# Routing and experts without the unread identity products on PE

**Profiler page.** How to read it: one execution, slowest core, us unless ns; L and a number is a source line. 1 busy time by engine, 2 the same in 40 slices (tenths; PEclk the granted TensorE clock), 3 DMA queues, 4 the chain that set the end, 5 groups by cost and what they waited for, 6 DMA issues and landing times.

```text
span 1474.8 us, 21980 instructions
## 1 busy us (share of the span) xinstructions
PE 1428.3 (97%) x9255; PEld 714.5 (48%) x9255; DVE 508.6 (34%) x1009; ACT 207.9 (14%) x485; POOL 61.0 (4%) x104
## 2 busy tenths in 40 slices
PE   9999999999999999999999999999999999999897
PEld 7777788886576463333333333333333333333322
DVE  3675426646123142322332232233224223222313
ACT  4334222220132030000000000000000000000002
POOL 4010202400000000000000000000000000000000
PEclk9999999999999999999999999999999999999999
DMA  7233435107735949999999999999999999999994
GB/s 225 86 98 113 121 103 147 32 18 254 282 122 193 373 206 385 431 430 424 432 429 427 426 433 428 428 427 428 432 428 430 425 434 428 428 427 432 428 428 175
DMA packets 74689, 471.86 MB, mean 320 GB/s; under 512 B 14660, under 2 KB 48155, under 8 KB 58080
## 3 DMA queue, kind: packets, MB, share of 16 engines
q1 hardware_dynamic: 74592, 470.46, 78.1%
HBM read 463.40 MB, written 7.05 MB: 319 GB/s over the span
## 4 chain that ended last, share of the span: by engine, by line
PE 45%; DMA 18%; DVE 1%; ACT 0%; issue 0%; SPq 0%; DVEq 0%
PE ps L2800 20%; PE ps L2837 12%; DMA w<-in_w_e_dram 10%; PE ps L2585 3%; PE ps L2768 3%; DMA wb<-in_w_e_dram 3%; DMA wa<-in_w_e_dram 3%; DMA wd<-in_w_e_dram 3%; PE ps L2792 1%; PE ps L2823 1%; PE ps L2589 1%; PE ps L2762 1%; PE ps L2828 1%; PE ps L2737 0%; PE ps L2745 0%
## 5 line engine op out<-in xcount | busy, mean ns | idle before, releaser
L3018 DVE TENSOR_SCALAR kvb<-ps 128x512 f32<-128x512 f32 x32 | 22.1, 692 | 610.2 <-PE ps L2800 610.2
L2837 PE MATMUL ps<-w,kvb 128*64 128x512 f32 x640 | 143.1, 596 | 4.8 <-DMA w<-in_w_e_dram 4.8
L2800 PE MATMUL ps<-wa,kvb 128*64 128x512 f32 x480 | 106.2, 595 | 2.4 <-DMA wa<-in_w_e_dram 2.4
L2800 PE MATMUL ps<-wb,kvb 128*64 128x512 f32 x480 | 105.8, 593 | 0.8 <-DMA wb<-in_w_e_dram 0.8
L2800 PE MATMUL ps<-wc,kvb 128*64 128x512 f32 x448 | 100.8, 603 | 2.5 <-DMA wc<-in_w_e_dram 2.5
L2800 PE MATMUL ps<-wd,kvb 128*64 128x512 f32 x448 | 98.7, 593 | 0.8 <-DMA wd<-in_w_e_dram 0.8
L480 PE MATMUL ps<-yT,wkv 128*128 128x288 f32 x352 | 90.9, 416 | 0.8 <-DVE yT L907 0.8
L3002 DVE TENSOR_TENSOR x<-x,ps 128x1024 f32<-128x1024 f32 x66 | 79.9, 1216 | 32.7 <-PE ps L2768 32.6
L2969 ACT ACTIVATE kvb<-kvb 128x512 f32<-128x512 f32 x32 | 20.2, 630 | 497.4 <-DVE kvb L3018 497.4
L2837 PEld LDWEIGHTS ps<-w,kvb 128*64 128x64 f32 x640 | 43.6, 137 | 90.0 <-issue 79.5
L480 PEld LDWEIGHTS ps<-yT,wkv 128*128 128x128 f32 x352 | 67.3, 194 | 22.2 <-issue 3.2
(11 more groups left out here) (643 smaller groups left out, 1677.9 us busy)
## 6 DMA issues: line engine op xcount, KB each, us to landing
w<-in_w_e_dram SPq DMA_DIRECT2D x40, 2048.0 KB, 22.4
wb<-in_w_e_dram SPq DMA_DIRECT2D x15, 4096.0 KB, 29.7
wa<-in_w_e_dram SPq DMA_DIRECT2D x15, 4096.0 KB, 27.1
wc<-in_w_e_dram SPq DMA_DIRECT2D x14, 4096.0 KB, 27.3
wd<-in_w_e_dram SPq DMA_DIRECT2D x14, 4096.0 KB, 30.1
w<-in_w_e_dram SPq DMA_DIRECT2D x6, 4096.0 KB, 35.1
wa<-in_w_e_dram SPq DMA_DIRECT2D x6, 2048.0 KB, 29.9
wc<-in_w_e_dram SPq DMA_DIRECT2D x6, 2048.0 KB, 30.9
```

Of the source, the lines that this page charges most:

```text
L2800: ins = nc.tensor.matmul(ps[CAP * half:CAP * half + CAP, g, :], xe[:, h, c, :], wu[h][:, c, c0:c0 + 512], start=False, stop=(h == 1 and c ...
L2837: ins = nc.tensor.matmul(ps[CAP * half:CAP * half + CAP, 2, :], actT[:, c, h, :], wd[:, h, c, 512 * half:512 * half + 512], start=(h == 0 ...
L3018: nc.vector.tensor_scalar(hg[:, :], ps[:, 0, :], LIMIT, None, ALU.min).then_inc(hg_ok, 1)
```

**Starting point.**

| | us |
|---|---|
| median of 3 runs | 1476.82 |
| lowest and highest | 1475.42, 1480.05 |
| the profiled execution | 1476.53 |
| its span, first to last instruction | 1474.8 |
| PE busy in the span | 1428.3 |
| DVE busy | 508.6 |
| ACT busy | 207.9 |
| mean granted clock of PE over the span | 0.992 |

**Task.**

```python
logits = h @ router_w + router_b              # 288 tokens x 32 experts
top_v, top_i = lax.top_k(logits, 4)
gates = softmax(top_v)
# for every token and each of its 4 experts e:
hc = h @ w1[e] + b1[e]                        # 1024 -> 2048
hg = minimum(hc[:, :1024], 7.0)
hl = clip(hc[:, 1024:], -7.0, 7.0)
act = hg * sigmoid(1.702 * hg) * (hl + 1.0)
y += gate * (act @ w2[e] + b2[e])             # 1024 -> 1024
```

**Modification.** The function `idle_products` and its four calls are taken out. The waits and all other instructions keep their order on every engine.

```diff
--- before.py
+++ after.py
@@ -2855,19 +2855,13 @@
                                              start=True, stop=True).then_inc(rep_done, 1)
                     ins.then_inc(summed, 1)
 
-                    def idle_products(n):
-                        for _ in range(n):
-                            nc.tensor.matmul(ps[:, 3, 0:P], ident[:], ident[:], start=True, stop=True)
-
-                    idle_products(2)
+
                     turn_logits()
-                    idle_products(3)
                     pe.wait_ge(shifted, 1)
                     for j, r in enumerate(quarter):
                         ins = nc.tensor.matmul(ps[r, 5, 0:DX], ident[:NS, :NS], x[:NS, 2, DX * j:DX * j + DX], start=True,
                                                stop=True, tile_position=(0, NS * j))
                     ins.then_inc(spread, 1)
-                    idle_products(7)
                     pe.wait_ge(masked, 1)
                     for i in range(3):
                         for j in range(i):
@@ -2875,7 +2869,6 @@
                         lhs, n = (stri4.rearrange("p j t -> p (j t)"), NS) if i == 2 else (stri, P)
                         ins = nc.tensor.matmul(ps[:, i, 0:NE], lhs, mask[:n, i, :], start=(i == 0), stop=True)
                     ins.then_inc(ranked, 1)
-                    idle_products(6)
                     pe.wait_ge(sel_ok, 1)
                     pe.wait_ge(h_ok, 3)
                     for c in range(2):
```

**Estimate beforehand.** The experts' weight stream bounds the kernel, its start hanging on the routing. Ranking 1.3 + gather 2.1 - 0.1 for removed products = +3.3 us on 1476.8, so 1480.1 us; range 1475.8 to 1483.5.

**Effect.** About level: a run takes 0.36% more time than it did.

The changed kernel took 1480.76 us (median of 10 runs, 1476.34 to 1482.57), the kernel before 1474.66 us in the 10 runs beside it (1470.01 to 1480.05). The ratio is 1.0036, with a 95% interval from 1.0022 to 1.0049. The time lies 0.7 us from the forecast of 1480.1 and inside the range. The forecast's own ratio, 1.0022, lies at the lower edge of that interval. The measured ratio is above the 0.3% that separated "same" from "slower" in the prediction, the side to which I gave 0.25; but its interval reaches to both sides of 0.3%, and a second comparison further down gave 1.0025, so these runs don't settle on which side the kernel lies.

What follows compares the result with a forecast made beforehand.

Steps and rivals of the forecast that it cites:

- slower: Whole-kernel outcome beyond the 0.3% (4.4 us) taken as distinguishable: upper edge of the short half clock plus the long one, chance 0.25.
- What bounds: Expert weight stream of 885 us: routing delays its first load at 554.95 us, and the shift reaches the end one to one.
- What hides the products: Routing: the 18 products stand in PE's turns of waiting, so removing them gives 0.1 us of path at best.
- That the clock falls: Routing without the products: PE's work gets thin, and its clock falls to 0.50 somewhere between 527 and 531 us.
- the clock stays up: Rival: only unbroken idleness counts, so nothing falls in the changed block; time 1476.7 us, chance 0.10.
- Ranking: PE's ranking in the routing, 1.64 us now, runs at half clock: 1.3 us more, between 1.0 and 1.6.
- Gather: PE's gather after the ranking loses 2.1 us until the clock is back, with ends of 1.5 and 3.05 us.
- the 4.5 us that I took: Time of PE's work from the gather's start until the full clock is back, between 3.6 and 6.1 us.
- The signs that I had named: Half clock beginning 527 to 531 us, ending 538 to 542; ranking near 2.9 us; load about 558.3; stream still 885 us.
- the third rival: Clock already half before the routing block, products no longer hidden: removal gains 2 us, 1474.8 us, chance 0.10.
- One reading behind the forecast of the fall: Profile at 393.5 us: the clock was 0.50 after transposes with idle pauses of 0.28 and 0.68 us around them.
- The half clock through the gather: Rival: clock returns only in the first expert, from 547.82 us; about +11 us, 1488 us, chance 0.12.

Runs made afterwards that it cites:

- same: The kernel before without any edit, measured against itself: ratio 1.0000 (0.9988 to 1.0011).
- bridge: Kernel before with 6 more unread products at the end of attention's output projection: ratio 1.0008 (0.9994 to 1.0021).
- on_path: Kernel before with 30 more full products between the wait for the selection and the first gather: ratio 1.0047 (1.0030 to 1.0064).
- attn_fill: Kernel before with 8 more unread products in the turning stage at the start of attention: ratio 1.0010 (0.9996 to 1.0024).
- attn_bridge: Kernel before with 8 more unread products in attention's turning stage and 4 at the end of its output projection: ratio 0.9991 (0.9980 to 1.0003).
- lean: Kernel before with 5 more unread products in attention's turning stage and 4 at the end of its output projection: ratio 0.9985 (0.9971 to 0.9998).
- late_gone: Kernel before without the late groups of 7 and 6 products; the 2 and 3 stay: ratio 1.0026 (1.0010 to 1.0043).
- early_gone: Kernel before without the early groups of 2 and 3 products; the 7 and 6 stay: ratio 1.0033 (1.0018 to 1.0048).
- rows32: Kernel before with all 18 products kept, but of 32 rows in place of 128: ratio 1.0032 (1.0020 to 1.0045).
- cols1: Kernel before with all 18 products kept at 128 rows, each moving one column in place of 128: ratio 1.0028 (1.0013 to 1.0043).
- all_gone: The changed kernel again without any edit, against the kernel before: ratio 1.0025 (1.0013 to 1.0036), median 1479.76 us.
- the clean pair: Profiles of the repeated changed kernel and the kernel before, both at full clock through the logits: block time 42.34 us, 3.47 us more than before.

**Why the prediction was right.**

**What bounds.** The step that a delay of the first load arrives whole at the end held: 919.3 to 922.2 us behind it in every profile, and +6.9 us by the ratio for 6.7 us put on the path.

**What hides the products.** I gave PE 0.1 us for being rid of them. Behind full clock it was 0: the turning starts 10.58 us after the block's first product with them and without, and the ranking 4.11 and 4.12 us behind that. Some 0.05 us between a result of DVE and the next product are there in any case (531.90, the end of DVE's mask at 531.64 + 0.26, and 531.96 in the changed kernel).

**That the clock falls.** It fell in the routing in every profile that lacked the products, at 530.2, 531.4 and 522.8 us, and did not begin to fall there in the kernel before, `same`, `bridge`, `on_path`, `attn_fill`, `attn_bridge` or `lean`. The runs without a profile say the same: each lists its mean granted clock, and the average is 0.9926 to 0.9928 for the kernel before in the three larger comparisons, but 0.9885 and 0.9895 for the changed kernel in its two, 0.9888 for `late_gone`, 0.9889 for `early_gone`, 0.9895 for `rows32` and 0.9893 for `cols1`. A mean lower by 0.0031 to 0.0042 over 1478 us is, by my estimate, 9 to 12 us more at half clock in an execution; the stretches in the two profiles are 10.1 us. The rival "the clock stays up" is refuted. No idle gap in these blocks is longer than 1.98 us, and `rows32` fell with PE busy for 13.31 of the 13.6 us before. By the rule of the Trainium skill ("TensorE: Matmul & The Clock Gate", section "Why this matters for your kernels") one long idle gap is what brings the clock down; the runs disagree with it, and show that it isn't sufficient to keep PE's queue filled.

**The price.** Ranking: forecast 1.3 us, measured 1.26 in both profiles. Gather: forecast 2.1, measured 2.20 and 2.30. Sum: forecast 3.3, measured 3.47 in the clean pair and 3.31 between the two that began at half clock. The clock came back 4.6 us after the gather began in `all_gone` (535.77 to 540.4) and at least 4.8 us in the changed kernel (536.69, still half at 541.5), near the 4.5 us that I took. The signs that I had named are there too: SP's load at 558.68 us in `all_gone` (forecast about 558.3), and the gather's first eight records in 3.78 us (forecast nearer 3.8 than 1.99). By ratio the change cost 1.0036 (1.0022 to 1.0049) in one comparison and 1.0025 (1.0013 to 1.0036) in the other; 3.5 us are 1.0024, inside both.

**Where it was off.** The forecast stood on 1476.82 us, the median of three runs. Ten runs of the same kernel gave 1474.66, so the base was 2 us high, and the time came out so close because the measured difference (6.1 us between medians, 5.3 by the ratio) was larger than the forecast one. The agreement of 0.7 us is partly luck. The term that was wrong is in the third rival: I priced a clock that is already low at -2 us for the change, since the products would stand in the way. It was low already in the profile of the changed kernel and in `same`, but the clock came back at 525.5 to 527.8 us, before the late products, and the change cost 3.3 us there too. In the way were only the first two, ahead of the turning: from the start of the last six records of the logits to the turning it takes 3.73 us in the changed kernel without them, 3.83 in `same` and 4.02 in `on_path` with them, all at half clock, so 0.1 to 0.3 us. The late products were in the way only where the clock fell among them: 0.84 us in `early_gone`, and in `rows32` 0.81 us before the ranking and 0.83 us before the gather (4.93 and 5.56 us against 4.12 and 4.73 in `all_gone`). One reading behind the forecast of the fall was loose as well: of the two pauses around 393.5 us, that of 0.68 us ends at 394.59 us, when the clock had already fallen, so only the shorter ones, of 0.28 us at most, lie ahead of it. That weakens idle time as its cause and not the forecast. The fall inside the first expert, 1.7 us in two of the 14 profiles, stood in none of the cases.

**The half clock through the gather** didn't happen: in all profiles at most the first of the four gathers ran slowly, and a part of the second (2.55 us for its first eight records in `rows32`, against 1.99).

**What to carry to other kernels.**

Work that nobody reads can be on the critical path by its effect on the clock: before removing filler from a matrix engine, count what is left of dense work in its place, not whether somebody waits for it. The filler that held the clock here was of 128 rows and 128 columns; with 32 rows, or with one column, it did not. It should also fit inside the wait at full clock (6 products of 0.22 us in a wait of 1.56 us were already 0.3 us too many). Where a kernel's own clock falls differ between executions, compare stages from their own first instruction, and subtract only between two executions in which the clock was the same at the stage's start.

**What the runs showed of the hardware.**

PE lost its clock although it was busy for 13.31 of 13.6 us, where the unread products had 32 rows (0.50 from 526.7 us in `rows32`), and so it did on products of one column with full weight loads (`cols1`), while the same number of full products held it at 1.00. Whether the clock falls at a given place depends on the execution: the kernel before had 0.50 at 393.5 to 400.2 us and 1.00 around 514 in one profile, and 0.50 from 512 to 525.5 us in another. In the ten profiles without filler at the end of attention it fell at exactly one of the two places. I had not expected that the later of them alone, 5.3 us in the logits (44.22 against 38.87 us of block time), would be larger than the effect of the change.
